# Moving the first weight quarters and the norm's two small matmuls at the start of each MLP of a two-layer decoder trunk

### Which function is being tuned?

```python
def _rmsnorm(x, g):
    y = x * lax.rsqrt(jnp.mean(x * x, axis=-1, keepdims=True) + EPS)
    return y * g

def _mlp(h, w1, w2):                       # w1 1024 x 4096, w2 4096 x 1024
    return jnp.square(jax.nn.relu(h @ w1)) @ w2

for i in range(2):
    mixer = (_even_mixer, _odd_mixer)[i]   # projections and attention
    x = x + mixer(_rmsnorm(x, norm_mix), ...)
    x = x + _mlp(_rmsnorm(x, norm_mlp[i]), w_mlp1[i], w_mlp2[i])
return _rmsnorm(x, norm_final)
```

### What was edited?

Five places are edited.

- TensorE, MLP: `sum_squares` comes after tile 4 of slab 0 (was 6), `spread` after tile 3 of slab 1 (was 4).
- TensorE, second mixer: `spread` comes after tile 3 of slab 1 (was 4).
- ScalarE, first group of an MLP: the two halves of quarter product 1 are rounded after slabs 1 and 3 (were 3 and 4).
- VectorE, start of an MLP: the low parts of the first quarter come behind the copy of the factors (were ahead of it); the two halves of the first quarter sum come behind them, ahead of the first take (were in slab 2).
- VectorE, first group: the low parts of quarter product 1 come in slabs 2 and 4 (were in 4 and 6).

```diff
--- before.py
+++ after.py
@@ -856,7 +856,7 @@
                     pe.wait_ge(slab_taken, n - 3)
                     wait = (lambda k: pe.wait_ge(xg_lo, XG_BEFORE[norm] + k + 1)) if s == 0 else None
                     part = {0: lambda: sum_squares(norm), 1: lambda: spread(norm)}.get(s) if isinstance(g, int) and g == 0 else None
-                    slab(n, (n0 + s) % 2, pj(n0 + s)[:, :], xn, wait, norm_part=part, after=6 - 2 * s)
+                    slab(n, (n0 + s) % 2, pj(n0 + s)[:, :], xn, wait, norm_part=part, after=4 - s)
 
             def fast_group(layer, n0, norm, g):
 
@@ -1200,8 +1200,8 @@
                 slab(n, n % 2, pj(n)[:, :], (xh, xl), (lambda k: pe.wait_ge(xg_lo, 2 * KT + k + 1)) if i == 0 else None,
                      hooks=hooks)
 
-            input_slab(0, {6: lambda: sum_squares("mix_o")})
-            input_slab(1, {4: lambda: spread("mix_o")})
+            input_slab(0, {4: lambda: sum_squares("mix_o")})
+            input_slab(1, {3: lambda: spread("mix_o")})
             input_slab(2)
             pe.wait_ge(slab_taken, N_IN1 + 2)
             slab_tiles(N_IN1 + 3, range(2), range(KT))
@@ -1454,8 +1454,8 @@
                             else:
                                 act.wait_ge(u_ready, u + s + 1)
                             copy(combo_h[:, c0:c1 + 1, j, :], src).then_inc(combo_hi, 1)
-                    if g == 0 and s in (3, 4):
-                        quarter_rounded(G, 1, (s - 3,))
+                    if g == 0 and s in (1, 3):
+                        quarter_rounded(G, 1, (s // 3,))
                 act.wait_ge(slab_done, base + KT)
                 quarter_rounded(G, 2)
                 act.wait_ge(product_done, BANKS_DONE * G + 2)
@@ -2145,9 +2145,12 @@
             def fast_group(layer, n0, g):
 
                 G, base = FAST * layer + g, n0 + KT * g
+                if g == 0:
+                    quarter_low(G, 0, 0)
+                    quarter_low(G, 0, 1)
+                quarter_sum(G, 0, 0)
+                quarter_sum(G, 0, 1)
                 if g:
-                    quarter_sum(G, 0, 0)
-                    quarter_sum(G, 0, 1)
                     quarter_low(G, 1, 0)
                     quarter_low(G, 1, 1)
                 for s in range(KT):
@@ -2156,10 +2159,6 @@
                     if u:
                         dve.wait_ge(u_ready, u)
                     v.scalar_tensor_tensor(u_scaled, pj(n)[:, :], 0.0, rstd[:, :], ALU.max, ALU.mult).then_inc(slab_taken, 1)
-                    if g == 0 and s == 2:
-                        quarter_sum(G, 0, 0)
-                    if g == 0 and s == 6:
-                        quarter_low(G, 1, 1)
                     if s == 6:
                         quarter_sum(G, 1, 0)
                     dve.wait_ge(u_ready, u + 1)
@@ -2175,10 +2174,8 @@
                         v.tensor_tensor(sums[:, 0, :], first[:, 2, :], first[:, 1, :], ALU.subtract).then_inc(sums_made, 1)
                         dve.wait_ge(sums_made, made + 3)
                         v.tensor_tensor(sums[:, 1, :], second[:, 0, :], sums[:, 0, :], ALU.subtract).then_inc(sums_made, 1)
-                    if g == 0 and s == 2:
-                        quarter_sum(G, 0, 1)
-                    if g == 0 and s == 4:
-                        quarter_low(G, 1, 0)
+                    if g == 0 and s in (2, 4):
+                        quarter_low(G, 1, s // 4)
                     if s == 6:
                         quarter_sum(G, 1, 1)
                     done = PARTS * G + 4 * j
@@ -2242,10 +2239,7 @@
                             add_squares(norm, m)
 
             def mlp(layer, n0, norm, following):
-                spread_factors(norm)
-                for half in range(2):
-                    quarter_low(FAST * layer, 0, half)
-                take_factors(norm, rstd[:, :])
+                rsqrt(norm, rstd[:, :])
                 for g in range(FAST):
                     fast_group(layer, n0, g)
                 plain_group(layer, n0, following)
```

### Where does the old version spend its time?

How to read it: one execution, slowest core, us unless ns; L and a number is a source line. 1 busy time by engine, 2 the same in 40 slices (tenths; PEclk the granted TensorE clock), 3 DMA queues, 4 the chain that set the end, 5 groups by cost and what they waited for, 6 DMA issues and landing times.

```text
span 1194.3 us, 17152 instructions
## 1 busy us (share of the span) xinstructions
PE 1146.9 (96%) x6469; PEld 983.3 (82%) x6469; DVE 837.8 (70%) x1358; ACT 589.0 (49%) x1042; POOL 427.0 (36%) x283
## 2 busy tenths in 40 slices
PE   6999988999999999999997899989999999999997
PEld 4788877888989989988865778878889899899886
DVE  5866688679678768565669799736787687684433
ACT  6677667455344354234473377844453443441333
POOL 2434232351141151147643375324521311412552
PEclk9999999999999999999998999999999999999999
DMA  5233331441431431143422100105323315211332
GB/s 156 78 110 87 107 111 45 141 124 54 156 91 54 159 88 53 40 145 96 98 55 70 35 19 23 50 19 157 114 65 137 100 47 176 81 59 35 102 93 88
DMA packets 154377, 105.15 MB, mean 88 GB/s; under 512 B 9062, under 2 KB 138385, under 8 KB 154306
## 3 DMA queue, kind: packets, MB, share of 16 engines
q1 hardware_dynamic: 153036, 104.09, 28.9%
q10 hardware_dynamic: 1270, 0.13, 0.1%
HBM read 102.04 MB, written 6.35 MB: 91 GB/s over the span
## 4 chain that ended last, share of the span: by engine, by line
PE 81%; DVE 10%; ACT 4%; issue 3%; POOL 1%; DMA 1%; SPq 0%; DVEq 0%; ACTq 0%
PE bank L786 24%; PE bank L787 24%; PE bank L788 24%; PE bank L990 3%; POOL wl L1785 1%; PE bank L1002 1%; ACT probs L1529 1%; PE bank L992 1%; PE bank L1003 1%; ACT wh L1292 1%; ACT ur L1292 1%; DVE score L2397 1%; DVE probs L2299 1%; DVE best L2393 1%; DVE probT_l L1966 1%
## 5 line engine op out<-in xcount | busy, mean ns | idle before, releaser
L1785 POOL TENSOR_TENSOR wl<-raw,wh 128x512 fp32r<-128x512 f32 (+1 forms) x187 | 321.8, 1738 | 627.2 <-ACT wh L1292 627.2
L786 PE MATMUL bank<-ur,wh 128*128 128x512 f32 (+1 forms) x784 | 296.8, 379 | 0.5 <-POOL wl L1785 0.2
L788 PE MATMUL bank<-ur,wl 128*128 128x512 f32 (+1 forms) x784 | 295.0, 376 | 0.0
L787 PE MATMUL bank<-ur,wh 128*128 128x512 f32 x688 | 267.9, 389 | 0.0
L1292 ACT ACTIVATE wh<-raw 128x1024 fp32r<-128x1024 f32 x123 | 128.9, 1053 | 230.5 <-PE bank L788 230.4
L786 PEld LDWEIGHTS bank<-ur,wh 128*128 128x128 f32 x784 | 147.8, 188 | 29.7 <-issue 3.6
L788 PEld LDWEIGHTS bank<-ur,wl 128*128 128x128 f32 x784 | 147.6, 188 | 27.2
L787 PEld LDWEIGHTS bank<-ur,wh 128*128 128x128 f32 x688 | 129.3, 188 | 26.5 <-issue 0.5
L787 PE MATMUL bank<-xhl,wh 128*128 128x512 f32 (+2 forms) x392 | 145.0, 370 | 0.0
L786 PE MATMUL bank<-xhl,wh 128*128 128x512 f32 (+1 forms) x296 | 123.5, 417 | 9.5 <-DVE xhl L2036 3.9
L788 PE MATMUL bank<-xhl,wl 128*128 128x512 f32 (+1 forms) x296 | 117.6, 397 | 0.0
(11 more groups left out here) (259 smaller groups left out, 2278.4 us busy)
## 6 DMA issues: line engine op xcount, KB each, us to landing
raw<-in_w_mlp SPq DMA_DIRECT2D x80, 512.0 KB, 3.9
raw<-in_w_in_e SPq DMA_DIRECT2D x18, 512.0 KB, 3.7
probs<-in_w_mlp SPq DMA_DIRECT2D x12, 512.0 KB, 4.8
rstd_qk<-in_w_mlp SPq DMA_DIRECT2D x12, 512.0 KB, 3.9
sq<-in_w_mlp SPq DMA_DIRECT2D x12, 512.0 KB, 5.2
raw<-in_w_in_o SPq DMA_DIRECT2D x10, 512.0 KB, 3.8
raw<-in_w_out_e SPq DMA_DIRECT2D x8, 512.0 KB, 4.1
raw<-in_w_out_o SPq DMA_DIRECT2D x8, 512.0 KB, 3.6
```

Source lines behind the costliest of these rows:

```text
L786: mm(dst, lhs[0], rhs[0], start=start, stop=False, skip_group_check=not check)
L787: mm(dst, lhs[0], rhs[1], start=False, stop=False, skip_group_check=not check)
L788: return mm(dst, lhs[1], rhs[0], start=False, stop=stop, skip_group_check=not check)
L1785: return nc.gpsimd.tensor_tensor(dst, a, b, ALU.subtract)
```

### What were the times without the change?

| | |
|---|---|
| time, median of 3 runs | 1194.98 us (1194.8 to 1196.22) |
| the profiled execution: its own time, its span | 1196.22 us, 1194.3 us |
| PE (TensorE matmul) busy | 1146.9 us, 96% |
| PEld (TensorE weight load) busy | 983.3 us, 82% |
| DVE (VectorE) busy | 837.8 us, 70% |
| ACT (ScalarE) busy | 589.0 us, 49% |
| POOL (GpSimd) busy | 427.0 us, 36% |
| chain that ended last | PE 81%; DVE 10%; ACT 4%; issue 3%; POOL 1%; DMA 1% |

### What did the forecast say?

TensorE was taken to bound each MLP's start, if its rounded weights come in time. Net 3.0 us per layer, 6.0 for two, less up to 0.7 us at the mixer, gave +5.4 us: 1200.4 us, 8 in 10 between 1197.0 and 1203.5.

### Did it help?

Run time went up by 0.89%.

The changed kernel takes 1205.55 us (median of 5 runs, 1203.56 to 1205.68) against 1194.8 us: slower by 0.9%, ratio 1.0089, 95% interval 1.0072 to 1.0105. The profiled execution took 1204.31 us, its span is 1202.5 us; that is 8.2 us over the span of before, whose profiled execution was the slowest of its five runs.

The account below looks back on a forecast made before the run.

Parts of the forecast that it names:

- The late weights: Start of each MLP: VectorE's first take moves from 252.58 to about 256.7, so slab 3's weights stall TensorE 3.7 us.
- The late weights as the only limit: Each MLP: TensorE bounds the start, held only by weights arriving in time; VectorE has less to do later; net 3.0 us.
- The clock: After the slab 3 stall: a granted clock that falls would add some us; no size in the sum.
- The second mixer: Odd mixer: the spread comes one tile earlier, so up to 0.7 us of TensorE's 0.88 us weight wait comes back.
- The returns in the MLP: Later in each MLP: the 0.75 us wait ahead of the first product and 0.4 us of smaller gaps go.
- 0.5 us more at slab 4: Each MLP: ScalarE's quarter of 1.04 us falls behind slab 1 and costs slab 4 about 0.5 us more.

### Why was the prediction wrong?

The main cause of the loss is the place of VectorE's work at the start of each MLP. The low parts of the first weight quarter, 2.36 us of work, left the time in which VectorE waits for the spread of the norm's factors (it now idles 3.19 us there). They went behind that wait, and the two sums of the quarter (2.4 us), which lay in slab 2, were put there too, all ahead of VectorE's first take of a slab. Two things hang on that take: the weights of slab 3, and VectorE's own chain, from the copy of the factors to the last low part that the first product needs, which grew from 35.90 to 39.95 us. With those low parts alone put back ahead of the copy the kernel took 1198.98 us instead of 1205.55; with all of VectorE's and ScalarE's order put back it took 1196.27 us. The forecast was 1200.4 us, slower by 5.4 us; measured was 10.75 us. Step by step:

- **The late weights, right.** The forecast said that the first take moves to about 256.7, that ScalarE then rounds slab 3's weights late, and that TensorE stands still for 3.7 us. Measured: the take at 256.05 and a stall of 3.43 us, in both MLPs.
- **The late weights as the only limit, wrong.** The forecast took the late weights for what sets the end, and VectorE for an engine with less to do later. When ScalarE rounded the weights one slab earlier, the stall at slab 3 vanished and the kernel took 1204.74 us all the same: TensorE waited 3.91 us for VectorE ahead of the first product. The two chains that begin at VectorE's first take end nearly together in the changed kernel (last low part at 290.73, first product at 291.27); mending one shows the other.
- **The clock, left out of the sum.** The forecast named a fall of the granted clock as something that would add to it, and gave it no time. Behind the 3.43 us stall the clock was 0.50 for 3.4 us in each MLP, which is 1.7 us lost. With 14 matmuls of data that nobody reads put into the stall it stayed at 1.00, but the first product came only 0.9 us earlier, and slab 4's weights were then 0.38 us late; the kernel took 1202.8 us, 2.75 us less by the medians, with intervals that overlap. Either half of the new order alone left the clock at 1.00 in the MLP: the sums and the earlier rounding (a stall of 1.76 us), or the low parts (1.2 us). Against the kernel with only TensorE's moves these halves put the first product, counted from the copy of the factors, 1.6 and 2.0 us later, and both together 4.2 us; with the clock kept it is 3.3 us, no more than the halves add up to.
- **The second mixer, misread.** The forecast counted 0.7 us back, at a wait of TensorE for weights that would come earlier with the spread. That came: the wait went from 0.88 to 0.22 us. But only the spread was taken to move, and the change also moves the sum of squares there, from behind tile 6 to behind tile 4. VectorE's last add is no earlier, so TensorE waits 1.57 us for it instead of 0.21, and its clock then is 0.50 for 3.4 us (593.5 to 596.9). Together 3.0 us are lost, and 2.3 us are left after the 0.7 us. With these two matmuls put back nothing was lost there. The step is off by 3.0 us (2.3 lost instead of 0.7 gained), the largest miss of the sum.
- **The returns in the MLP, about right.** The forecast had 1.15 us of smaller waits going per MLP and 0.5 us more at slab 4. By the traces 1.5 us comes back behind the slow clock, of which 0.75 us is the wait ahead of the first product; slab 4 had no wait.

The sum with the measured terms, from the traces: 2 x 3.7 (MLPs) + 2.3 (mixer) = 9.7 us, against 2 x 3.05 - 0.7 = 5.4 us in the forecast. The mixer is 3.0 us of the difference, the MLPs 0.7 us each: the clock's 1.7 us that the sum left out, less the 0.5 us at slab 4 that never came and smaller misses of the other terms. The two profiled executions differ by less, 8.2 us, because that of the kernel before lost 1.0 us more in the attention and 0.4 us more ahead of the first MLP, where nothing was changed. The medians differ by 10.75 us; the 1 us beyond the sum is less than the runs of the kernel before differ among themselves (1192.3 to 1196.22).

The growth of VectorE's chain, 4.05 us, can be split by the traces. The low parts are 2.36 us, other VectorE instructions run 0.8 us longer in sum (busy time 31.21 to 34.35), and VectorE idles 0.9 us more, mostly waiting for ScalarE. With the clock kept by the 14 matmuls the busy time is 33.52 us and the chain 39.07 us, so the 0.8 us goes with the slow clock. What stays open: the two sums ahead of the first take and the earlier rounding by ScalarE were only run together (1.6 us per MLP), so their shares are not shown. Nor is it shown why the 1.57 us wait in the mixer brings the slow clock in some kernels and not in others.

### What carries over to other kernels?

Work that fills an engine's idle time ahead of a wait costs nothing as long as it fits, and behind the wait it is paid if the next stage needs that engine's chain: here 2.36 us of work cost 2.0 to 2.6 us per MLP. Look for the idle time ahead of a wait before moving anything past it. When a stall is found, count the other chains that start at the same event, because mending the one that shows may give nothing (3.43 us became 3.91 us elsewhere). A consumer moved to an earlier place gains only if its input is there; here the earlier place in the mixer met an add that ended no sooner, and the wait cost 1.4 us and a slow clock 1.6 us more.

### What did the runs show of the hardware?

The same stall does not always end in the slow clock. In the second mixer TensorE waited 1.57 us in six of the kernels that ran: in four the granted clock then fell to 0.50, and from the sum to the spread it took about 7.4 us (7.42 after the change); in two it stayed at 1.00, and it took 5.8 us. So this one stall had two prices, 1.6 us apart. In the MLP a stall of 1.76 us left the clock at 1.00, and stalls of 3.43 and 3.91 us were followed by 0.50. The slow stretch is not always equally long either: behind a stall of 3.4 us in the MLP it lasted 3.4 us in the changed kernel and 5.4 us in the first MLP of the one whose mixer was put back, where the first product then came 1.2 us later (41.71 us behind the copy of the factors instead of 40.49).

A VectorE instruction of the same form took 1.22 us or 2.31 us. The low part of the second quarter's second half, before and then after, with GpSimd's row after it:

```profile
283.33 1.22 DVE L1966 TENSOR_TENSOR probT_l<-probs,w_late_l 128x1024 fp32r<-128x1024 f32 x1
```

```profile
277.02 2.73 POOL L1785 TENSOR_TENSOR wl<-raw,wh 128x512 fp32r<-128x512 f32 x2 [3.38 <-ACT wh L1292]
...
278.52 2.31 DVE L1966 TENSOR_TENSOR probT_l<-probs,w_late_l 128x1024 fp32r<-128x1024 f32 x1
```

Moved to slab 4, it starts while GpSimd works and ends 1.08 us after GpSimd does (280.83 and 279.75), as if it had begun only then; that is 1.09 us more for this instruction. One of the two sums, which no longer runs beside GpSimd, got shorter (1.89 us before, 1.22 us after), so the chain does not grow by all of it. The Trainium skill ("SBUF — State Buffer", SBUF: two separate sides) says that a GpSimd instruction that reads SBUF and a VectorE instruction with two SBUF inputs take a shared pair of ports in turn, one blocked for the whole instruction of the other; the trace agrees, with 1.22 us alone and 2.31 us beside GpSimd.
